# Squares of the input ahead of the modulation vector, and rounded parts first in the key and value tiles

### What is the reference?

```python
# one layer of the first block, its mixing part
h = rmsnorm(x, g_pre_mix[l])
(c_q, c_kv, k_r, p_in, s_u, s_v, cv_b, cv_c, cv_x,
 gate_logits) = split_cols(h @ w_in[l])
y_a = mla_branch(c_q, c_kv, k_r, g_cq[l], g_ckv[l], w_uq[l], w_ukv[l], cos, sin) @ w_br_a[l]
y_b = pool_branch(p_in, pool_w[l], pool_scale[l]) @ w_br_b[l]
y_c = sgu_branch(s_u, s_v, g_sgu_v[l], sgu_w[l], sgu_b[l]) @ w_br_c[l]
y_d = conv_branch(cv_b, cv_c, cv_x, conv_w[l]) @ w_br_d[l]
...
# the second block begins with the modulation vector
mod = jax.nn.silu(c) @ w_mod[layer] + b_mod[layer]
mod_c = jax.nn.silu(c_ctx) @ w_mod[layer] + b_mod[layer]
```

### Which lines change?

At the start there is one product more, of constants, into bank 7, which the first sum writes over. The squares go to the four buffers of `tmp` instead of the two halves of `spread`. ScalarE forms squares and rounded parts before the SiLU of the modulation input, and uses the SiLU and the square root once on a constant ahead of their use. VectorE forms the lower parts of x between its squares. `k_r` and the `s_v` tiles use the rounded weights with both parts of the input first, and then the residual weights. The second latent tile is read out inside `apply`.

```diff
--- before.py
+++ after.py
@@ -592,12 +592,13 @@
                         block_product(b_out + m, bank[m % 4][:, :], (m + odd) % 2, m_hi, m_lo, range(KT))
 
             pe.wait_ge(const_loaded, 16)
+            mm(bank[7][:, :], ones, rope, start=True, stop=True)
             for k in range(KT):
                 if k % 2:
                     pe.wait_ge(x_sq_odd, k // 2 + 1)
                 else:
                     pe.wait_ge(x_sq, k // 2 + 1)
-                mm(bank[7][:, :], ones, squares[k % 2], start=(k == 0), stop=(k == KT - 1)).then_inc(x_summed, 1)
+                mm(bank[7][:, :], ones, tmp[:, k % 4, :], start=(k == 0), stop=(k == KT - 1)).then_inc(x_summed, 1)
             free(0, 0)
             full_first(B_CQ, bank[0][:, :], B_CQ % 2)
             free(1, 0)
@@ -613,12 +614,8 @@
 
                 def k_r(half):
 
-                    b = B_KR[half]
-                    take(BL * l + b)
-                    for t in range(4):
-                        last = product(kr_out[:, :], b % 2, t, raw_hi[:, 4 * half + t, :],
-                                       raw_lo[:, 4 * half + t, :], half == 0 and t == 0, half == 1 and t == 3)
-                    last.then_inc(blocks_done, 1)
+                    block_product(BL * l + B_KR[half], kr_out[:, :], B_KR[half] % 2, raw_hi, raw_lo,
+                                  range(4 * half, 4 * half + 4), half == 0, half == 1)
 
                 for u, b in ((4, B_PIN[0]), (5, B_PIN[1]), (6, B_SU), (7, B_SU + 1)):
                     if u < 6:
@@ -646,14 +643,22 @@
                                       start=True, stop=True)
                         last.then_inc(cq_ss, 1)
                 for half in range(2):
+                    slot = (B_SV + half) % 2
+                    pe.wait_ge(hi_split, BL * l + B_SV + half + 1)
+                    for tt in range(TT):
+                        out = early_bank(8 + tt) if half == 0 else bank[tt]
+                        tok = slice(tt * P, tt * P + P)
+                        for t in range(4):
+                            k, cols = 4 * half + t, slice(t * 256, t * 256 + 256)
+                            mm(out[:, 0:256], act_hi[:, k, tok], w_hi[:, slot, cols], start=(k == 0), stop=False)
+                            mm(out[:, 0:256], act_lo[:, k, tok], w_hi[:, slot, cols], start=False, stop=False)
                     take(BL * l + B_SV + half)
                     for tt in range(TT):
-                        out = early_bank(8 + tt) if half == 0 else bank[tt]
+                        tok = slice(tt * P, tt * P + P)
                         for t in range(4):
-                            k = 4 * half + t
-                            tok = slice(tt * P, tt * P + P)
-                            last = product_tok(out[:, 0:256], (B_SV + half) % 2, slice(t * 256, t * 256 + 256),
-                                               act_hi[:, k, tok], act_lo[:, k, tok], k == 0, k == KT - 1)
+                            k, cols = 4 * half + t, slice(t * 256, t * 256 + 256)
+                            last = mm(bank[tt][:, 0:256], act_hi[:, k, tok], w_lo[:, slot, cols], start=False,
+                                      stop=(k == KT - 1))
                     last.then_inc(blocks_done, 1)
                 pe.wait_ge(cq_spread, l + 1)
                 for j in range(8):
@@ -1258,19 +1263,21 @@
             act.dma_start(g_pre[:, :], io["g_pre"][0]).then_inc(g_pre_loaded, 16)
             act.dma_start(cs[:, :, :], io["cs"]).then_inc(cs_loaded, 16)
             act.wait_ge(const_loaded, 16)
+            run(root[:, 5:6], ones[:, 0:1], ACT.Silu)
+            def raw_high(l, k):
+                run(raw_hi[:, k, :], resid[:, k, :], ACT.Copy, scale=g_pre[:, k:k + 1]).then_inc(raw_hi_ready, 1)
+
+            act.wait_ge(g_pre_loaded, 16)
+            for k in range(KT):
+                act.wait_ge(x_ready, k + 1)
+                if k % 2 == 0:
+                    if k >= 4:
+                        act.wait_ge(x_summed, k - 4 + 1 + 2)
+                    run(tmp[:, k % 4, :], resid[:, k, :], ACT.Square).then_inc(x_sq, 1)
+                raw_high(0, k)
             act.wait_ge(cs_loaded, 16)
             run(cs[:, :, :], cs[:, :, :], ACT.Silu).then_inc(cs_ready, 1)
-            def raw_high(l, k):
-                run(raw_hi[:, k, :], resid[:, k, :], ACT.Copy, scale=g_pre[:, k:k + 1]).then_inc(raw_hi_ready, 1)
-
-            act.wait_ge(g_pre_loaded, 16)
-            for k in range(KT):
-                if k % 2 == 0:
-                    act.wait_ge(x_ready, k + 1)
-                    act.wait_ge(x_summed, k + 1)
-                    run(squares[0], resid[:, k, :], ACT.Square).then_inc(x_sq, 1)
-                act.wait_ge(x_ready, k + 1)
-                raw_high(0, k)
+            run(root[:, 5:6], ones[:, 0:1], ACT.Sqrt)
             for l in range(DEPTH):
                 x_norm(2 * l)
                 act.wait_ge(x_ready, 16 * l + 8)
@@ -1636,8 +1643,8 @@
                                            ALU.mult, ALU.mult).then_inc(t_ready, 1)
                     if k >= 1:
                         low(k - 1)
-                    if k == 4:
-                        latent(l, 2)
+                    if k in (2, 4):
+                        latent(l, k // 2)
                 low(KT - 1)
 
             def latent(l, u):
@@ -1770,19 +1777,22 @@
                 dve.wait_ge(x_loaded[k], 16)
                 v.memset(credit[:, 20 + k:21 + k], 0.0).then_inc(x_ready, 1)
                 if k % 2:
-                    dve.wait_ge(x_summed, k + 1)
-                    v.tensor_tensor(squares[1], resid[:, k, :], resid[:, k, :], ALU.mult).then_inc(x_sq_odd, 1)
-            dve.wait_ge(x_ready, 8)
-            dve.wait_ge(g_pre_loaded, 16)
-            for k in range(KT):
-                raw_low(0, k)
+                    if k >= 4:
+                        dve.wait_ge(x_summed, k - 4 + 1 + 2)
+                    v.tensor_tensor(tmp[:, k % 4, :], resid[:, k, :], resid[:, k, :], ALU.mult).then_inc(x_sq_odd, 1)
+                    if k == 3:
+                        dve.wait_ge(g_pre_loaded, 16)
+                    if k >= 3:
+                        for j in (k - 3, k - 2):
+                            raw_low(0, j)
+            for j in (KT - 2, KT - 1):
+                raw_low(0, j)
 
             for l in range(DEPTH):
                 dve.wait_ge(x_root, 2 * l + 1)
                 v.reciprocal(rstd_row, root_row).then_inc(x_rstd, 1)
                 dve.wait_ge(x_rstd, l + 1)
-                for u in range(2):
-                    latent(l, u)
+                latent(l, 0)
                 if l > 0:
                     dve.wait_ge(mods_done, l)
                     v.tensor_copy(mod_sb[:, l - 1, :], bank[5][:, 0:32]).then_inc(mod_ready, 1)
```

More of the change, by code:

```diff
@@ L1260, in _ @@
             act.wait_ge(const_loaded, 16)
-            act.wait_ge(cs_loaded, 16)
-            run(cs[:, :, :], cs[:, :, :], ACT.Silu).then_inc(cs_ready, 1)
+            run(root[:, 5:6], ones[:, 0:1], ACT.Silu)
             def raw_high(l, k):
@@ L1267, in _ @@
             for k in range(KT):
+                act.wait_ge(x_ready, k + 1)
                 if k % 2 == 0:
-                    act.wait_ge(x_ready, k + 1)
-                    act.wait_ge(x_summed, k + 1)
-                    run(squares[0], resid[:, k, :], ACT.Square).then_inc(x_sq, 1)
-                act.wait_ge(x_ready, k + 1)
+                    if k >= 4:
+                        act.wait_ge(x_summed, k - 4 + 1 + 2)
+                    run(tmp[:, k % 4, :], resid[:, k, :], ACT.Square).then_inc(x_sq, 1)
                 raw_high(0, k)
+            act.wait_ge(cs_loaded, 16)
+            run(cs[:, :, :], cs[:, :, :], ACT.Silu).then_inc(cs_ready, 1)
+            run(root[:, 5:6], ones[:, 0:1], ACT.Sqrt)
             for l in range(DEPTH):
```

### What did one profiled run look like?

One profiled execution on the slowest core, in us unless ns is written; L12 is line 12 of the kernel. 1 busy time (PEld: TensorE's weight loads), 2 busy tenths in 40 slices (PEclk: granted clock), 3 DMA queues, 4 the chain that ended last, 5 costly groups with the idle time before them and its releaser, 6 DMA issues.

```text
span 2562.9 us, 33850 instructions
## 1 busy us (share of the span) xinstructions
PE 2507.7 (98%) x11928; PEld 2035.8 (79%) x11928; DVE 1125.4 (44%) x1656; ACT 582.5 (23%) x998; POOL 1784.7 (70%) x816
## 2 busy tenths in 40 slices
PE   8999999899999999999999999989999999899999
PEld 5877788688888787878778888868888788688887
DVE  6664423644454756442364445455127732311100
ACT  3133312211110323331231111032223520211100
POOL 6766778588888576667858888724352467588887
PEclk9999999999999999999999999989998999999999
DMA  4222233233365232232323336511122223233343
GB/s 140 85 82 80 90 91 93 71 93 95 114 204 188 69 91 82 82 85 89 97 67 98 98 118 203 204 33 50 50 66 83 66 82 94 71 98 93 95 119 102
DMA packets 70203, 250.74 MB, mean 98 GB/s; under 512 B 8305, under 2 KB 8433, under 8 KB 70001
## 3 DMA queue, kind: packets, MB, share of 16 engines
q1 hardware_dynamic: 66816, 241.74, 30.8%
q10 hardware_dynamic: 3312, 7.95, 0.9%
HBM read 247.56 MB, written 2.10 MB: 97 GB/s over the span
## 4 chain that ended last, share of the span: by engine, by line
PE 65%; POOL 12%; issue 11%; DMA 9%; DVE 2%; SPq 0%; ACT 0%; POOLq 0%; DVEq 0%; ACTq 0%
PE bank L479 15%; PE bank L475 15%; PE bank L476 15%; DMA w_raw<-weights 9%; POOL w_lo L401 7%; POOL w_hi L398 6%; PE bank L429 3%; PE bank L431 3%; PE bank L430 3%; PE bank L735 1%; PE bank L1100 1%; PE bank L435 1%; PE bank L436 1%; PE bank L437 1%; PE bank L744 1%
## 5 line engine op out<-in xcount | busy, mean ns | idle before, releaser
L398 POOL TENSOR_TENSOR w_hi<-w_raw,one 128x1024 fp32r<-128x1024 f32 x405 | 777.6, 1920 | 737.6 <-PE bank L479 444.8
L401 POOL TENSOR_TENSOR w_lo<-w_raw,w_hi 128x1024 fp32r<-128x1024 f32 x405 | 1008.8, 2491 | 31.9
L475 PE MATMUL bank<-act_hi,w_hi 128*128 128x512 f32 x1808 | 712.7, 394 | 2.7 <-POOL w_hi L398 2.7
L476 PE MATMUL bank<-act_lo,w_hi 128*128 128x512 f32 x1808 | 703.9, 389 | 0.0
L479 PE MATMUL bank<-act_hi,w_lo 128*128 128x512 f32 x1872 | 464.3, 389 | 0.0
L479 PEld LDWEIGHTS bank<-act_hi,w_lo 128*128 128x128 f32 x1872 | 350.8, 188 | 73.5 <-issue 1.0
L475 PEld LDWEIGHTS bank<-act_hi,w_hi 128*128 128x128 f32 x1808 | 339.5, 188 | 80.1 <-issue 8.5
L476 PEld LDWEIGHTS bank<-act_lo,w_hi 128*128 128x128 f32 x1808 | 339.4, 188 | 73.2 <-issue 3.8
L475 PE MATMUL bank<-f_hi,w_hi 128*128 128x512 f32 x528 | 205.4, 389 | 0.0
L476 PE MATMUL bank<-f_lo,w_hi 128*128 128x512 f32 x528 | 205.4, 389 | 0.0
L479 PE MATMUL bank<-f_hi,w_lo 128*128 128x512 f32 x528 | 131.4, 389 | 0.0
(11 more groups left out here) (424 smaller groups left out, 3501.9 us busy)
## 6 DMA issues: line engine op xcount, KB each, us to landing
w_raw<-weights SPq DMA_DIRECT2D x405, 512.0 KB, 3.6
mod_raw<-mods SPq DMA_DIRECT2D x48, 512.0 KB, 4.3
bias<-bias ACTq DMA_DIRECT2D x8, 512.0 KB, 4.5
resid<-x SPq DMA_DIRECT2D x8, 256.0 KB, 5.4
out<-resid ACTq DMA_DIRECT2D x8, 256.0 KB, 4.5
params<-params ACTq DMA_DIRECT2D x2, 534.5 KB, 3.6
ctx_raw<-ctx SPq DMA_DIRECT2D x1, 1024.0 KB, 4.8
second<-second SPq DMA_DIRECT2D x1, 972.5 KB, 6.8
```

What stands on the lines that cost most here:

```text
L398: nc.gpsimd.tensor_tensor(w_hi[:, j, :], w_raw[:, j, :], one[:, 0:1].to_broadcast([P, 1024]), ALU.mult)\
L401: nc.gpsimd.tensor_tensor(w_lo[:, j, :], w_raw[:, j, :], w_hi[:, j, :].bitcast(F32), ALU.subtract).then_inc(blocks_split, 1)
L475: mm(out, w_hi[:, slot, tile * P:tile * P + P], rows_hi, start=start, stop=False)
L476: mm(out, w_hi[:, slot, tile * P:tile * P + P], rows_lo, start=False, stop=False)
```

### How fast was the old version?

| what | before |
|---|---|
| median of 3 runs, us | 2563.85 (2563.47 to 2564.03) |
| the profiled execution's own time, us | 2564.73 |
| its span, us | 2562.9 |
| mean granted clock of TensorE | 0.982 |
| TensorE busy, us (share) | 2507.7 (98%) |
| GpSimd busy, us (share) | 1784.7 (70%) |
| VectorE busy, us (share) | 1125.4 (44%) |
| ScalarE busy, us (share) | 582.5 (23%) |
| chain that ended last: TensorE, GpSimd, issue, DMA | 65%, 12%, 11%, 9% |

### Faster or slower?

The edit hardly moved the run time (-0.17%).

| what | before | after |
|---|---|---|
| median, us (12 runs of each) | 2564.66 | 2561.22 |
| lowest to highest, us | 2563.47 to 2569.54 | 2559.88 to 2565.85 |
| ratio after to before, 95% interval | | 0.9983 (0.9975 to 0.9991) |
| the profiled execution's own time, us | 2564.73 | 2561.25 |
| its span, us | 2562.9 | 2559.5 |

The change makes the kernel 0.17% faster, 0.09 to 0.25% by the interval: 4.4 us by the ratio, 3.4 us by the two spans, where 10.5 us were forecast. TensorE's busy time has grown by 3.3 us.

What follows compares the result with a forecast made beforehand. TensorE was taken to bound the kernel nearly everywhere, so earlier instruction starts count. The start's 6.1 us plus the key and value tiles' 4.4 make 10.5 us, from 2563.85 to about 2553.4 us, range 2551.0 to 2558.0.

Steps and rivals of the forecast that it cites:

- The square sums would end near 15.3 us: Start: with four buffers, VectorE's four squares and four lower parts end near 14.5 us, the sums near 15.3.
- Three runs of eight products follow; the lower parts are there by then: First block: products at 0.227 us each take 5.5 us without waiting; it ends near 20.9 instead of 27.05.
- The gain of the start would stay: Second block: GpSimd has its rounded parts whole at 21.30 us, in time, so the 6.1 us gain should stay.
- The key and value tiles save 4.4 us: Both layers: tiles no longer wait for residual weights; with restarts 0.8, 1.1, 1.3 and 1.2 us, together 4.4.
- The risks: Two ways to lose: granted clock falling to 0.975, about 2571 us; start contention keeping half of 6.1 us. Slower: 0.03.
- a far-off case: Whole kernel: denser start shifts stages, granted clock falls from 0.982 to 0.975, about 2571 us; chance of slower 0.03.
- contention as a loss of half of the start's gain: Start: weaker loss, VectorE and GpSimd contend, keeping half of the 6.1 us; no chance of its own given.

Runs made afterwards that it cites:

- the start alone: The changed kernel with the old order of products in the key tiles and the value tiles; 2562.26 us, ratio to before 0.9983 (0.9974 to 0.9993).

### Why was the prediction wrong?

The forecast was 2553.4 us with a range from 2551.0 to 2558.0; the time is 2561.22. The direction was right. Of the 10.5 us forecast, 4.4 came by the ratio and 3.4 by the spans. The main cause of the outcome is that TensorE's clock fell to 1.2 GHz at two places where it had not before, behind a wait at the start and behind a row of one-column products: 1.3 and 1.6 us, 2.9 of the 7.1 us missing between the two traces. The second, nearly as large in the traces, is that VectorE is held up by GpSimd at the start: 2.8 us, and the wait behind which the clock fell. Of the rest 1.2 us are lost elsewhere and 0.2 were sizes. Over all executions, splitting the row of one-column products shortened the changed kernel by 3.1 us by the medians (2558.10 us), and holding GpSimd's second split back by 1.4 (2559.81), which the scatter does not separate from zero.

- **The square sums would end near 15.3 us: held.** The first block's products began at 15.03 us.
- **"Three runs of eight products follow; the lower parts are there by then", so that the first block ends near 20.9 us: this step failed.** The lower parts of the input (`raw_lo`, formed by VectorE) had been priced at 0.94 us each, the mean of eight. In the kernel before, that mean mixes one of 2.86 us, formed while GpSimd split a block, and seven of 0.74 formed while it stood still. The change moves more of them under the splits. After it, a square took 2.37 us and the next four lower parts took 8.60 us together. TensorE waited 1.70 us, and the block ended near 23.5. With GpSimd's second split held back until the lower parts were there, the four took 4.84 us, the second block began 2.1 us earlier, and the span was 3.6 us shorter (2555.9 against 2559.5); the medians were 1.4 us apart.
- **The gain of the start would stay: half right.** The next block met the fallen clock (granted 0.50 from 22.9 to 26.3 us) and took 6.8 us instead of 5.5. Of a lead of 3.3 us, 2.0 were left, where 6.1 were forecast. With the split held back the clock did not fall there in the one trace. Clock and hold-up together are the 4.1 us missing from the start.
- **The key and value tiles save 4.4 us: the waits went, the time did not.** In the first layer the trace shows 2.1 us gained where 1.9 were forecast, and in the second 0.8 at the key tiles and 1.3 at the value tiles where 2.5 were. (The second layer's second key tile gained nothing: the blocks ahead of it and behind it now wait 0.26 and 0.23 us, where GpSimd, which splits without a pause there, has the rounded weights ready about 0.1 us before they start.) But in the second layer the clock fell at 883.1 us, right behind 24 one-column products, and cost 1.6 us. Alone on the kernel before, the new order of these tiles met such a fall in both layers and brought nothing: 2564.43 us, ratio 0.9996 (0.9987 to 1.0006). With the one-column products split in two groups beside it, the same order gave 2560.62 us, ratio 0.9978 (0.9968 to 0.9988), while the split alone gave 0.9993 (0.9984 to 1.0002). The changed kernel with that split took 2558.10 us. And the start without the new order has the ratio of the whole change, 0.9983; its span is 1.5 us longer and its median 1.0. So in the measured change the new order of products is worth between nothing and 1.5 us, although its waits are gone. With the one-column products split it is worth 4.1 us (2560.62 against 2564.76 with the split alone): the forecast had the waits right, and put at nothing the clock behind the products that follow them.
- **The risks: named, but not as they came.** The clock was put as a far-off case, a kernel slower as a whole, and contention as a loss of half of the start's gain. They came together, as short falls of the clock and a long hold-up, and the range had no room for both. The price of the far-off case was too low as well: it put a mean granted clock of 0.975 instead of 0.982 at 7 us. In the changed kernel one fall of 3.4 us to half the clock takes 0.0007 off the mean and cost 1.6 us, so by an estimate from these numbers 0.007 would cost some 17 us.
- **The rest.** Some 1.2 us of the lead in the trace is lost elsewhere: 0.5 between the first layer's value tiles and the second layer's key tiles, 0.7 from behind the second layer's value tiles to the end. In the stretches of the norms the clock is at 1.2 GHz in both kernels. No run was made for this.

The hold-up agrees with what the Trainium skill states in SBUF — State Buffer, sections "Who interferes with whom" and "SBUF: two separate sides": a VectorE instruction with two inputs in SBUF contends with a GpSimd instruction that reads SBUF, and the one that comes second blocks fully. The traces agree: VectorE's lower part has two such inputs and took 0.74 us free and up to 2.86 under a split, while the reciprocal, with one, took 3.34 us and left the two halves of the split that GpSimd made beside it at 1.90 and 2.41 us (with the second split held back).

That the clock is throttled by default and released by activity, with the two levels 1.2 and 2.4 GHz, is what the Trainium skill states in TensorE: Matmul & The Clock Gate, section "What's actually happening". The traces show both levels and the falls behind light work.

### What carries over to other kernels?

A group's mean hides two prices when another engine comes and goes beside it, so look at single operations and ask beside what the moved ones will run. A wait taken from a TensorE-bound path is time saved only if the granted clock behind it stays up. A row of one-column products nearby is best broken up among full ones: here that decided whether the saved waits were worth some 4 us (2564.76 to 2560.62 with the row broken up) or nothing that can be told from zero (ratio 0.9996).

### What did the runs show of the hardware?

- TensorE's clock fell to 1.2 GHz with no idle time at all ahead of it, behind 2.6 us of one-column products, and cost 1.6 us in the changed kernel's second layer (a lead of 4.4 us became 2.8). With the key and value tiles alone changed it did so in both layers. The same row in the same place of the program did not make it fall in the first layer of the changed kernel, nor in either layer of the profiled execution of the kernel before. In the trace's clock records the first rise came at 9.2 us after the change and at 10.7 with the start alone, although the first instructions are the same; the single 512-column products last 1.06 us before it. So what the program issues up to a place does not fix the moment of a change of the clock by itself; no run here settled what decides whether the row makes it fall.
- While GpSimd splits without a pause, VectorE gets one of its two-input operations through for each of GpSimd's: in the changed kernel VectorE's operations ended at 14.4, 17.2, 19.5 and 22.3 us, each about 0.55 us after one of GpSimd's ended (13.87, 16.65, 18.95, 21.72). GpSimd pays too: 2.34 and 2.69 us for the two halves of a split beside VectorE, 1.89 and 2.40 without it.
